# Four edits to the schedule of a layer with attention, S5 and experts: order of the value products, waits of the mixing and projection stages, queue of the first weights

## The edit

Four edits. The value products take key tiles in the order 2, 3, 1, 0 and wait for ScalarE's copies only ahead of tile 0. TensorE no longer waits at the end of a mixing block to signal it; SyncE and ScalarE count the products' own semaphore. VectorE's four operations of a block are reordered, and the output projection waits for the eighth mixed chunk only ahead of its eighth product. The first chunk of `u_w` is issued by ScalarE's queue, ahead of the S5 parameters.

```diff
             for c in range(KC):
                 sp_.dma_start(xTc[:, c, :], a["x_t"][c]).then_inc(s_xu[c], 16)
-                sp_.dma_start(w_u[:, c, :], a["u_w"][c]).then_inc(s_xu[c], 16)
+                if c > 0:
+                    sp_.dma_start(w_u[:, c, :], a["u_w"][c]).then_inc(s_xu[c], 16)
...
             for d in range(2, KC):
-                sp_.wait_ge(s_midd, d - 1)
+                sp_.wait_ge(s_dm, 5 * (d - 1))
                 sp_.dma_start(mid[d % 2], a["mid_w"][d]).then_inc(s_mid[d % 2], 16)
-            sp_.wait_ge(s_midd, KC)
+            sp_.wait_ge(s_dm, 5 * KC)
...
-                pe.wait_ge(s_pta, 2 * (w + 1))
                 pe.wait_ge(s_ptd, 4 * (w + 1))
                 if b == 0 and n >= 1:
                     pe.wait_ge(s_ot, n)
-                for kt in range(TT):
+                for kt in (2, 3, 1, 0):
+                    if kt == 0:
+                        pe.wait_ge(s_pta, 2 * (w + 1))
                     for h in range(2):
                         m = pe.matmul(ps[7][64 * h:64 * h + 64, kt * P:L],
                                       vg[:, kt, b * KV + (n // 2) * HD:b * KV + (n // 2 + 1) * HD],
                                       ptbuf[:, (2 * w + h) % 4, KOFF[kt]:KOFF[kt] + L - kt * P],
-                                      start=(b == 0 and kt == 0), stop=False, skip_group_check=True)
+                                      start=(b == 0 and kt == 2), stop=False, skip_group_check=True)
...
                         else:
-                            pe.wait_ge(s_mix, 4 * pd + pj - 2)
+                            pe.wait_ge(s_mix, 4 * pd + pj - 1)
...
                     mm(bank, w, o, rhs, nk)
-                pe.wait_ge(s_dm, 5 * (d + 1))
-                pe.nop().then_inc(s_midd, 1)
...
                 if t == 0 and h == 0:
                     pe.wait_ge(s_wo, 16)
-                    pe.wait_ge(s_mix, 4 * KC)
+                    pe.wait_ge(s_mix, 4 * (KC - 1))
                 for c in range(KC):
+                    if t == 0 and h == 0 and c == KC - 1:
+                        pe.wait_ge(s_mix, 4 * KC)
                     m = pe.matmul(ps[2 * t + h][:, :], mixT[:, c, t * P:(t + 1) * P], w_out[:, c, h * 512:(h + 1) * 512],
                                   start=(c == 0), stop=(c == KC - 1))
...
+            act.dma_start(w_u[:, 0, :], a["u_w"][0]).then_inc(s_xu[0], 16)
             act.dma_start(prm, a["s5_params"]).then_inc(s_prm, 16)
...
                 if t == 0:
-                    act.wait_ge(s_midd, KC)
+                    act.wait_ge(s_dm, 5 * KC)
...
                 dve.wait_ge(s_sig, 3 * d + 3)
+                dve.tensor_tensor(b[:, 2, :], b[:, 2, :], b[:, 1, :], ALU.mult).then_inc(s_mix, 1)
                 dve.wait_ge(s_dm, 5 * d + 4)
                 dve.tensor_tensor(b[:, 0, :], b[:, 0, :], ps[(5 * d + 3) % 8][:, :], ALU.mult).then_inc(s_mix, 1)
                 dve.wait_ge(s_dm, 5 * d + 5)
+                dve.wait_ge(s_mix, 4 * d + 2)
                 dve.tensor_tensor(b[:, 2, :], b[:, 2, :], ps[(5 * d + 4) % 8][:, :], ALU.mult).then_inc(s_mix, 1)
-                dve.wait_ge(s_mix, 4 * d + 2)
-                dve.tensor_tensor(b[:, 2, :], b[:, 2, :], b[:, 1, :], ALU.mult).then_inc(s_mix, 1)
                 dve.wait_ge(s_mix, 4 * d + 3)
                 dve.tensor_tensor(mixT[:, d, :], b[:, 0, :], b[:, 2, :], ALU.add).then_inc(s_mix, 1)
```

More of the change, by code:

```diff
@@ L273, in build_kernel @@
         s_tr = sem("s_tr"); s_pta = sem("s_pta"); s_ptd = sem("s_ptd"); s_pv = sem("s_pv"); s_ot = sem("s_ot")
-        s_mid = [sem("s_mid0"), sem("s_mid1")]; s_midd = sem("s_midd")
+        s_mid = [sem("s_mid0"), sem("s_mid1")]
         s_dm = sem("s_dm"); s_sig = sem("s_sig"); s_mix = sem("s_mix")
```

## What the kernel has to compute

```python
o = gates[..., 0:1] * o_cmp + gates[..., 1:2] * o_slc + gates[..., 2:3] * o_win
y_a = o @ w_attn_up
y_s = s5_layer(u, ...)
z = gelu(y_s)
y_b = (z @ s5_w_val) * sigmoid(z @ s5_w_gate + s5_b_gate)
mixed = merge[:, :, 0] * y_a + merge[:, :, 1] * y_b
x = layer_norm(DN_ALPHA * x + mixed @ w_out, ln1_g, ln1_b)
y_m = hier_moe(x, ...)      # top 2 of 64 experts, 1024 -> 256 -> 1024
x = layer_norm(DN_ALPHA * x + y_m, ln2_g, ln2_b)
```

## The kernel as it stood

| | |
|---|---|
| time, median of 3 runs | 1009.16 us (1006.41 to 1009.58) |
| the profiled execution | 1009.67 us, span 1007.9 us |
| TensorE busy (PE) | 894.7 us, 89% |
| VectorE, ScalarE, GpSimd busy | 31%, 17%, 16% |
| mean granted TensorE clock | 0.988 of full speed |
| DMA | 255.36 MB, mean 253 GB/s |
| chain that ended last | PE 59%, SPq 22%, DMA 6%, DVE 5%, issue 4%, ACT 4% |

### One profiled run, no edit

How to read it: one execution, slowest core, us unless ns; L and a number is a source line. 1 busy time by engine, 2 the same in 40 slices (tenths; PEclk the granted TensorE clock), 3 DMA queues, 4 the chain that set the end, 5 groups by cost and what they waited for, 6 DMA issues and landing times.

```text
span 1007.9 us, 14487 instructions
## 1 busy us (share of the span) xinstructions
PE 894.7 (89%) x4962; PEld 501.0 (50%) x4962; DVE 309.9 (31%) x812; ACT 173.9 (17%) x396; POOL 160.9 (16%) x260
## 2 busy tenths in 40 slices
PE   7999998989999999999978889888898877777765
PEld 3445875544444444345755555555555544443432
DVE  6980665760111111125651111111111111111117
ACT  1222148651000000101111111111111111111110
POOL 2010014430000000000012222222222221222210
PEclk9999999999999999999999999999999999999988
DMA  8243823028322221070599999999999999999645
GB/s 301 71 82 98 103 35 157 2 74 362 128 74 73 73 80 66 16 323 21 214 384 420 419 419 422 423 418 419 424 422 418 422 421 424 423 421 425 263 181 216
DMA packets 44552, 255.36 MB, mean 253 GB/s; under 512 B 15162, under 2 KB 15690, under 8 KB 28099
## 3 DMA queue, kind: packets, MB, share of 16 engines
q1 hardware_dynamic: 34132, 244.68, 61.4%
q0 software_dynamic: 10240, 9.64, 3.7%
q10 hardware_dynamic: 144, 0.55, 0.1%
HBM read 257.32 MB, written 21.04 MB: 276 GB/s over the span
## 4 chain that ended last, share of the span: by engine, by line
PE 59%; SPq 22%; DMA 6%; DVE 5%; issue 4%; ACT 4%; ACTq 0%; DVEq 0%; POOLq 0%
PE ps L663 19%; SPq L353 9%; PE ps L802 8%; SPq L346 8%; PE ps L699 6%; PE ps L442 6%; PE ps L822 5%; DMA reg_bo<-experts 4%; PE ps L434 3%; PE ps L620 2%; ACT arena L978 2%; SPq L351 2%; PE ps L503 2%; SPq L410 1%; SPq L350 1%
## 5 line engine op out<-in xcount | busy, mean ns | idle before, releaser
L802 PE MATMUL ps<-arena,reg_a 128*64 128x256 f32 x1024 | 117.1, 380 | 10.8 <-DMA arena<-experts 8.9
L1536 DVE TENSOR_TENSOR small<-reg_u,ps 128x128 f32<-128x128 f32 x62 | 17.9, 288 | 349.0 <-ACT reg_u L1047 349.0
L663 PE MATMUL ps<-xT,arena 128*128 128x512 f32 x256 | 111.7, 594 | 2.2 <-PE ps L663 2.2
L802 PEld LDWEIGHTS ps<-arena,reg_a 128*64 128x64 f32 x1024 | 83.1, 137 | 53.5 <-issue 30.5
L1668 POOL DMA_INDIRECT ye_scratch<-reg_bo,reg_u x62 | 62.7, 1011 | 232.1 <-ACT reg_bo L1054 224.9
L663 PEld LDWEIGHTS ps<-xT,arena 128*128 128x128 f32 x256 | 48.1, 190 | 65.6 <-issue 65.6
L822 PE MATMUL ps<-arena,small 128*64 128x512 f32 x256 | 63.2, 612 | 13.9 <-DVE small L1543 13.0
L1054 ACT COPY reg_bo<-ps 128x512 f32<-128x512 f32 x62 | 36.3, 586 | 207.7 <-PE ps L822 207.7
L699 PE MATMUL ps<-reg_a,reg_bo 128*128 128x512 f32 x128 | 57.5, 607 | 2.3 <-DVE reg_bo L1373 2.3
L663 PE MATMUL ps<-reg_u,arena 128*128 128x512 f32 x128 | 57.5, 592 | 0.0
L442 PE MATMUL ps<-xT,reg_bo 128*128 128x512 f32 x128 | 55.7, 595 | 0.0
(11 more groups left out here) (277 smaller groups left out, 1160.1 us busy)
## 6 DMA issues: line engine op xcount, KB each, us to landing
arena<-experts SPq DMA_DIRECT2D x32, 2048.0 KB, 35.3
arena<-experts SPq DMA_DIRECT2D x32, 1024.0 KB, 35.0
reg_bo<-experts SPq DMA_DIRECT2D x8, 2048.0 KB, 38.4
reg_a<-experts SPq DMA_DIRECT2D x8, 2048.0 KB, 39.5
arena<-mid_w SPq DMA_DIRECT2D x8, 1792.0 KB, 7.6
xT<-experts SPq DMA_DIRECT2D x7, 2048.0 KB, 36.5
x<-experts SPq DMA_DIRECT2D x7, 2048.0 KB, 38.4
reg_bo<-experts SPq DMA_DIRECT2D x8, 1024.0 KB, 38.4
```

Source lines behind the costliest of these rows:

```text
L663: m = pe.matmul(ps[bank][:, :], w[:, (o + c) * P:(o + c + 1) * P], rhs[:, c, :], start=(c == 0), stop=(c == nk - 1))
L802: m = pe.matmul(ps[2 + c % 2][64 * h:64 * h + 64, 0:DE], xgT[:, x, BLK * (c % 2):BLK * (c % 2 + 1)], gates[k][:, x * 512 + h * DE:x * 512 ...
```

## Measured

The kernel now needs 1.3% less time.

The changed kernel takes 995.62 us (median of 4 runs, 994.91 to 995.9) where the kernel before took 1008.91 us beside it: a ratio of 0.9872, 95% interval 0.9854 to 0.989. That is 13.3 us faster. The forecast was 1001.5 us, with a range down to 998.5 only. The profiled execution took 994.91 us, with a span of 993.2 us.

The account below looks back on a forecast made before the run. The prediction took TensorE to bound most of the front and transfers the expert stage; 3.5 + 2.0 + 2.3 + 0.4 = 8.2 us, less 0.5 us for spillage, gave 1001.5 us, between 998.5 and 1005.0.

Parts of the forecast that it names:

- the four places: Attention loop, mixing blocks, output projection and first weights: gaps in TensorE's work to be closed, 8.2 us in sum.
- the direction: Whole kernel: faster, chance 0.90; no change 0.08, slower 0.02.
- the transfer-bound stage: Expert stage: bound by transfers at 408 GB/s, DMA share 0.98; an earlier front moves it as a whole.
- the value products: Attention loop: eight waits for ScalarE's copy of the last probability tile, 6.1 us in all; 3.5 us counted as gain.
- a discount for other waits: Attention loop: part of the 6.1 us comes back as waits of scores or transposes, so only 3.5 us counted.
- the drains: Between the eight mixing blocks: TensorE drains and restarts, seven waits summing to 2.2 us; 2.0 us counted as gain.
- the first weights: Kernel start: the first weights leave one issue of 0.42 us earlier; 0.4 us counted as gain.
- spillage: Behind the front: the gain reaches the end nearly undiminished, with 0.5 us taken off.
- The output projection: Ahead of the projection: the 2.3 us wait for VectorE's last sum goes entirely, covered by seven of eight chunks.
- the same delay of 0.4 us: Kernel start: the S5 parameters leave 0.4 us later, the price of issuing the first weights earlier.
- The way in which the forecast saw the gain lost: Expert stream: 1.5% slower by collisions, eating 6.5 us, giving 1008 us; chances 0.08 no change, 0.02 slower.

## Afterwards

### Why the change gained 13 us where 8 were forecast

The main cause of the outcome is that TensorE was the bound of the front of the kernel, up to routing: closing its gaps let the first routing product start 14.9 us earlier in the traced pair (at 499.26 us instead of 514.14; 1.6 us of this is a fall of the clock that another execution of the kernel before did not have there), and the gain came through to the end, as the stretch behind the first routing product took 493.9 us in the changed kernel and 493.8 before. The forecast had the four places, the direction and the transfer-bound stage right. It failed in the sizes of its terms: it put the value products 1.6 us too low (a discount for other waits, most of which did not come), the drains 1.8 us too low (the listed wait taken for the whole cost) and the first weights 1.7 us too low (one issue counted, not the wait for the bytes). It also took off 0.5 us for spillage that was not seen. These make 5.6 us, as much as the outcome lay above the forecast gain of 7.7 us; that the two agree to the tenth is partly luck, given intervals of a microsecond and more.

1. **The value products: forecast 3.5 us, measured 5.1.** The forecast took the 6.1 us of waits for ScalarE's copies and assumed that 2.6 us would come back as other waits, since the loop also passes through VectorE and ScalarE. Only 1.2 us came back (a wait for VectorE's copies), which leaves 4.9 us; the other 0.2 us is not accounted for. With the old order put back alone, the kernel took 1000.83 us against 995.62, and the stretch up to mixing grew from 187.91 to 193.01 us. ScalarE and VectorE had room: ScalarE is busy 43.6 of the 69 us from 160 to 229 in the kernel before, VectorE 48.0, TensorE 62.1. The busy times could have said that: TensorE was at 90% and the others at 70% or less, so a wait removed from it was likely to be a gain, unless a dependence closed the loop elsewhere.

2. **The drains between mixing blocks: forecast 2.0 us, measured 3.8.** The forecast took the listed waits, seven of 0.3 us. With the drains put back alone the kernel took 999.24 us, and mixing grew by 3.79 us, 0.54 for each drain, while the profile again listed 0.3 for each. The other 0.24 us of each drain is probably lost overlap, which no run isolates: a pass of 512 columns lasts 592 ns in the trace, whose ends of products are modelled, but passes in a stream start 429 ns apart (192.27 us over 448 passes). If a drain exposes the 163 ns difference as well, 0.30 + 0.16 leaves 0.08 us open. The Trainium skill, in "TensorE: Matmul & The Clock Gate", section "Step-by-step: what each phase is for", says that the drain of one product overlaps the fill of the next, so that a lone product costs more than one in a stream; the 592 ns beside the 429 ns agree in direction.

3. **The output projection: forecast 2.3 us, measured 1.8 and 3.7.** The stall of 2.3 us went, as forecast. With the old wait and VectorE's old order alone put back into the changed kernel, mixing to the first projection product took 2.32 us longer and the products behind it 0.24 us more, and the kernel 1.8 us more. The same edit alone in the kernel before gained 3.7 us (interval 2.4 to 5.2). The two figures differ by 1.9 us, and each is uncertain by more than 1 us. Part of the difference may be the clock, which the forecast did not consider. In the trace of the kernel before, the granted clock read 0.50 (1.2 of 2.4 GHz) from the stall on for some 3 us, and the first part of the projection took 1.6 us longer than with a full clock (30.19 against 28.57). But a second trace of the same kernel had the same stall and no fall, and its whole span was no shorter (1007.8 against 1007.9 us), since its stretch behind the first routing product took 2.1 us more. Of four traced executions with the bare stall, two lost the clock there; of the six without it, or with it filled by products, none did. So the stall looks like a risk to the clock, not a fixed price: at half the draws, 1.6 us would be 0.8 us in the mean, an estimate from four executions. How often it falls in the kernel before, and whether the drains ahead of it matter (the fall was seen in two of three executions with drains, in none of one without), stays open.

4. **The first weights: forecast 0.4 us, measured 2.1.** The forecast counted one issue of 0.42 us. The first product started at 4.12 us instead of 6.24, of which the longer first input projection (30.48 us instead of 30.15) took back 0.3, and with this edit alone the kernel was 2.3 us faster (interval 1.7 to 4.0, from the ratio 0.996 to 0.9983). What counted is when the bytes land, and with it the order of the transfers: in the kernel before, the weights stood behind the first tokens on SyncE's queue while the 536 KB of S5 parameters moved on the other. With the parameters first and the weights behind them on that second queue, the weights landed at 7.93 us instead of 4.07, and the kernel took 998.98 us. How the 2.1 us divide between the tokens and the parameters that no longer go ahead of the weights was not measured. The forecast also gave the S5 parameters the same delay of 0.4 us; it was 2.4 us (ScalarE's first exponential at 7.45 us instead of 5.03), but it cost nothing that shows. The Trainium skill, in "DMA: Bandwidth & Descriptors", section "Issuing engines are not separate DMA queues", says that issuing on several engines saves only the sequencer's time; by that rule the edit would be worth one issue, the 0.42 us of the trace. The run with the parameters first agrees that a second queue is not worth anything in itself; the 2.1 us saved here are more than the issue, and the edit also changed what stands ahead of the weights.

5. **The spillage of 0.5 us behind the front: none seen.** The rest of the projection, norm and routing took 56.14 us in both. The expert stage moved 408 GB/s in both, over the 280 us compared. The stretch from the first routing product to the end differed by 3.1 us between executions (493.8 to 496.9 us in ten traces of the two kernels and their variants), so 0.5 us could not be told in one pair. The way in which the forecast saw the gain lost, a weight stream 1.5% slower through other collisions, did not happen.

The four edits, each measured by itself in time, are worth 5.2 (old order of the value products put back), 3.6 (drains put back), 1.8 (projection's wait put back) and 2.3 us (weights moved alone): 12.9 us of the 13.3. With the 3.7 us of the projection's edit alone in the kernel before, in place of the 1.8, they would be 14.8 us, so the agreement is closer than the measurements can promise. The traced pair differs by 14.7 us; in that pair the kernel before lost 1.6 us to the clock at the projection, though its second trace, without that loss, was as long.

### What to carry to other kernels

Where one engine bounds a stage and the others are well under it, count a wait of that engine as gained nearly in full (here 5.1 of 6.1 us in the attention loop), and price a drain from the start-to-start distance across it, not from the listed wait: here 0.54 us against 0.30. Split a wait for several producers so that each product waits only for what it reads, latest last. At the start of a kernel, ask which bytes lie ahead of those that the first product needs, on every queue; and take a second trace before a clock fall is put into the sum.

### What the runs showed of the hardware that was not expected

- After the same idle time of 2.3 us ahead of the output projection the granted clock fell to 0.50 in two of four executions and stayed at 1.00 in two, once each way in the same unchanged kernel. A fall lengthened the first part of the projection by about 1.6 us.
- After routing the clock fell in some executions and not in others, and the time to the end does not follow from that alone: the changed kernel's clock read 0.5 between 502 and 508 us, and its stretch from the first routing product on took 493.9 us; in the second trace of the kernel before the fall lay between 512 and 522 us, with 495.9 us; with the projection's wait put back there was none, with 494.4 us.
- At the start of the kernel 256 KB landed 3.29 us after its issue with nothing ahead of it on its queue, 6.71 us with 536 KB ahead of it.
- The first input projection's 128 passes took between 29.2 and 30.7 us in ten executions; its first weight loads stand 0.86 us apart in pairs and later ones 0.43 us, although the clock column reads 1.00 there. That pace changes at about 11 us in the trace of the kernel before and at about 10 us in that of the changed one.
